# Unread full-row products on TensorE in the last tile's scan block and the gate block, with a SiLU and two heads' decays issued earlier

### What is the reference?

```python
# SSD, per head
y     = scores @ xdt + (C @ S) * exp(cum)
S_new = S * exp(cum[-1]) + (B * w_end).T @ xdt
# gated DeltaNet, per head
u     = triangular_solve(lower, rhs)
o     = (q k^T * decay) @ u + (q * exp(cum)) @ S
S_new = S * exp(last) + (k * exp(last - cum)).T @ u
# gates
y = rmsnorm(y * silu(z)) * g        # SSD, two groups of 384 columns
o = rmsnorm(o) * g * silu(z)        # DeltaNet, per head of 128
x = x + concat(attention, y, o) @ w_out
```

### What was edited?

A helper issues products of a 128 x 128 matrix of ones with the identity, repeated to 512 or 256 columns, into a PSUM bank that nobody reads afterwards. They stand in some waits of TensorE in both blocks, at the end of each block's program on TensorE, and one of 256 columns ahead of each of the 24 narrow updates. ScalarE does the SiLU of the last tile's z and the decays of DeltaNet heads 0 and 1 after its SSD decays, ahead of its wait for the transposed SSD state; before, they stood behind that. The store of the last DeltaNet head's sample states is issued at the start of the second block, ahead of the loads of the projection weights on the same queue.

```diff
+def keep_busy(pe, sb, bank, times, width=512):
+    for _ in range(times):
+        pe.matmul(bank[:, 0:width], sb["ones"][:, :], bc(sb["ident"][:, :].unsqueeze(1), [P, width // P, P]),
+                  start=True, stop=True)
...
# scans_tail, sync
-            for h in range(HC):
+            for h in range(HC - 1):
                 sp.wait_ge(d["upd_out"], 2 * h + 2)
                 sp.dma_start(dram["gdn_sample"][0, :, h].rearrange("b k v -> k b v"), st_smp[:, :, h, :]).then_inc(saved, 16)
...
# scans_tail, tensor, ssd()
                 pe.wait_ge(s["own_ready"], 1)
+                pe.wait_ge(d["y_read"], 1)
+                keep_busy(pe, sb, flat(c_ps[0]), 3)
                 pe.wait_ge(s["intra_out"], 1)
                 for x in range(12):
...
                     if x >= 4:
                         pe.wait_ge(s["upd_out"], x - 3)
+                    keep_busy(pe, sb, flat(e_ps[x % 4]), 1, 256)
                     pe.matmul(e_ps[x % 4][:, :, :], xdtw[rows, P * q:P * (q + 1)], b_own[rows, q // 3, :, :],
                               start=True, stop=True).then_inc(s["upd"], 1)
+                pe.wait_ge(s["upd_out"], 9)
+                keep_busy(pe, sb, flat(e_ps[0]), 2)
                 pe.wait_ge(s["upd_out"], 12)
...
# scans_tail, tensor, delta()
                 last.then_inc(d["o_done"], 1)
                 yield
+                pe.wait_ge(s["upd_out"], 12)
+                keep_busy(pe, sb, flat(e_ps[0]), 3)
                 pe.wait_ge(d["o_out"], 1)
...
+                    keep_busy(pe, sb, flat((*a_ps, *c_ps)[x % 4]), 1, 256)
                     pe.matmul((*a_ps, *c_ps)[x % 4][:, :, :], wk[rows, h, :], u_own[rows, h, :, :],
                               start=True, stop=True).then_inc(d["upd"], 1)
+                keep_busy(pe, sb, flat(e_ps[0]), 4)
...
# scans_tail, scalar, ssd(), behind the 48 SSD decays
+                act.wait_ge(tg["z_tail"], 32)
+                act.activation(z_tail[:, 0:2 * DBm], z_tail[:, 0:2 * DBm], ACT.Silu).then_inc(tg["silu"], 1)
+                act.wait_ge(kq_used, HC)
+                decay_states(0)
+                decay_states(1)
                 act.wait_ge(s["sT_turned"], 1)
...
# scans_tail, scalar, delta()
-                act.wait_ge(kq_used, HC)
-                for h in range(HC):
-                    for b in range(DB):
-                        act.activation(st_smp[:, b, h, :], st_smp[:, b, h, :], ACT.Copy, scale=sb["el"][:, 5 + b, 12 + h:13 + h]
-                                       ).then_inc(d["decayed"], 1)
-                act.wait_ge(tg["z_tail"], 32)
-                act.activation(z_tail[:, 0:2 * DBm], z_tail[:, 0:2 * DBm], ACT.Silu).then_inc(tg["silu"], 1)
+                for h in range(2, HC):
+                    decay_states(h)
...
# gate_and_norm, sync
+            sp.dma_start(dram["gdn_sample"][0, :, HC - 1].rearrange("b k v -> k b v"), sample_states(sb)[:, :, HC - 1, :]
+                         ).then_inc(sb["states_saved"], 16)
             for q in range(PARTS):
...
# gate_and_norm, tensor
                 if i >= 2:
+                    if i > 2:
+                        pe.wait_ge(s["out"], 3 * i - 7)
+                    keep_busy(pe, sb, ps[3 * i % 8][:, :, :].rearrange("p a b -> p (a b)"), (2, 5, 5)[i - 2])
                     pe.wait_ge(s["normed"], i - 1)
...
+            pe.wait_ge(s["out"], 8)
+            keep_busy(pe, sb, ps[7][:, :, :].rearrange("p a b -> p (a b)"), 3)
```

More of the change, by code:

```diff
@@ L1766, in _, with decay_states @@
         def _(act):
+            def decay_states(h):
+                for b in range(DB):
+                    act.activation(st_smp[:, b, h, :], st_smp[:, b, h, :], ACT.Copy, scale=sb["el"][:, 5 + b, 12 + h:13 + h]
+                                   ).then_inc(d["decayed"], 1)
             def ssd():
```

### What did one profiled run look like?

The page is one execution under the profiler, slowest core; times in us unless marked ns, Lnnn a source line. Parts: engine busy times, 40 slices in busy tenths (PEclk is TensorE's granted clock), DMA queues, the critical chain, the costliest instruction groups (busy, mean ns, idle before and its releaser), DMA issues. The chain is left out here.

```text
span 3015.1 us, 50167 instructions
## 1 busy us (share of the span) xinstructions
PE 2846.5 (94%) x20343; PEld 2652.2 (88%) x20343; DVE 2326.9 (77%) x2969; ACT 1179.4 (39%) x1796; POOL 658.0 (22%) x450
## 2 busy tenths in 40 slices
PE   7999999999985888879998999999999999999998
PEld 6947889999864787658888999999999999999998
DVE  6149997996845665568868898989888888888887
ACT  4331222223843111663235555555555333333332
POOL 4553344683631442422410000000000000000000
PEclk9999999999996999869999999999999999999999
DMA  5543334687954010374434666666668765555543
GB/s 194 147 135 93 91 114 118 197 286 221 340 190 138 1 43 1 99 212 123 136 120 134 183 193 185 195 184 202 188 200 278 264 209 201 197 171 196 190 155 108
DMA packets 503428, 499.73 MB, mean 166 GB/s; under 512 B 33834, under 2 KB 438986, under 8 KB 501301
## 3 DMA queue, kind: packets, MB, share of 16 engines
q1 hardware_dynamic: 464336, 423.53, 46.0%
q0 software_dynamic: 12928, 42.02, 3.9%
q10 hardware_dynamic: 25936, 30.98, 3.0%
HBM read 381.13 MB, written 116.52 MB: 165 GB/s over the span
## 5 line engine op out<-in xcount | busy, mean ns | idle before, releaser
L3779 PE MATMUL om_ps<-om_hc,om_ring 128*128 128x272 f32 x5376 | 681.1, 290 | 9.3 <-issue 7.7
L3779 PEld LDWEIGHTS om_ps<-om_hc,om_ring 128*128 128x128 f32 x5376 | 680.0, 189 | 10.4 <-issue 7.8
L3796 PE MATMUL om_ps<-om_hc,om_ring 128*128 128x272 f32 x5376 | 680.6, 289 | 3.8 <-DVE om_ring L3828 3.0
L3796 PEld LDWEIGHTS om_ps<-om_hc,om_ring 128*128 128x128 f32 x5376 | 679.7, 189 | 4.7 <-DVE om_ring L3828 3.6
L4029 ACT ACTIVATE om_ring<-om_late 128x1024 fp32r<-128x1024 f32 x301 | 318.7, 1059 | 384.9 <-PE om_ps L3796 265.0
L3828 DVE TENSOR_TENSOR om_ring<-om_late,om_ring 128x1024 fp32r<-128x1024 f32 x301 | 366.0, 1220 | 72.0 <-ACT om_ring L4029 71.7
L598 PEld LDWEIGHTS pm_ps<-h,w_ring 128*128 128x128 f32 x2688 | 350.3, 190 | 14.7 <-issue 14.6
L598 PE MATMUL pm_ps<-h,w_ring 128*128 128x280 f32 x2688 | 354.9, 293 | 5.1 <-issue 4.1
L538 POOL TENSOR_TENSOR w_ring<-w_raw,w_ring 128x1024 fp32r<-128x1024 f32 (+2 forms) x102 | 233.1, 2308 | 285.0 <-ACT w_ring L641 284.8
L4029 ACT ACTIVATE om_ring<-om_raw 128x1024 fp32r<-128x1024 f32 x155 | 164.1, 1059 | 202.6 <-PE om_ps L3796 122.6
L624 PE MATMUL pm_ps<-w_ring,h 128*128 128x512 f32 (+2 forms) x1152 | 237.9, 365 | 2.7 <-PEq L2791 2.7
(11 more groups left out here) (607 smaller groups left out, 3926.8 us busy)
## 6 DMA issues: line engine op xcount, KB each, us to landing
hid_scratch<-om_x SPq DMA_DIRECT2D x64, 952.0 KB, 7.4
om_hc<-hid_scratch SPq DMA_DIRECT2D x56, 1088.0 KB, 11.5
w_raw<-in_w_in SPq DMA_DIRECT2D x112, 512.0 KB, 3.8
om_late<-in_w_up SPq DMA_DIRECT2D x85, 512.0 KB, 4.9
om_late<-in_w_down SPq DMA_DIRECT2D x85, 512.0 KB, 5.2
om_raw<-in_w_up SPq DMA_DIRECT2D x43, 512.0 KB, 5.1
om_raw<-in_w_down SPq DMA_DIRECT2D x43, 512.0 KB, 5.3
ao_raw<-in_w_out SPq DMA_DIRECT2D x32, 384.0 KB, 3.9
```

Source lines behind the costliest of these rows:

```text
L3779: last = pe.matmul(ps[:, bank_of(q, idx), 0:HM], f32r(ring[:, n % SLOTS, a, P * k:P * (k + 1)]), f32r(hc[:, c, b, k, :]), start=(idx in (0 ...
L3796: last = pe.matmul(ps[:, bank_of(q, idx) + i, 0:HM], w, f32r(hc[:, slot, b, GJ * half + j, :]), start=(idx in (0, 1, 3) and j == a == b == 0),
```

### What were the times without the change?

| what | value |
|---|---|
| time, median of 3 | 3023.45 us (3023.38 to 3030.76) |
| profiled execution, its own time | 3017.14 us |
| its span in the profile | 3015.1 us |
| TensorE busy | 2846.5 us (94%) |
| VectorE busy | 2326.9 us (77%) |
| ScalarE busy | 1179.4 us (39%) |
| mean granted TensorE clock | 0.966 |

### Did it help?

New time over old: 1.0097, so slower.

The change made the kernel slower: 3057.68 us median (3049.49 to 3065.71, 5 runs) against 3029.01 us (3023.38 to 3033.59, 5 runs) for the kernel before; the ratio is 1.0097, with a 95% interval of 1.0076 to 1.0119. The profiled execution took 3059.32 us, its span is 3057.3 us, and the mean granted clock 0.970.

A forecast was written before the change was run, and what follows sets the result against it. The prediction took the two blocks as chains across engines, with VectorE pacing the updates: -7.5 us for the last tile's block, +2.5 gate block, -1.5 projection, net -6.5 us, giving 3016.5 us, range 3009 to 3025 us.

The forecast's parts named there:

- The fillers hold the clock up: In the last tile's block: 128-row fillers were expected to hold up TensorE's clock, which had been 0.50 with only narrow products left.
- VectorE then paces the updates: In both update loops: VectorE, no longer idle 0.42 us per pair, sets the pace, giving back 12 x 0.42 = 5.0 us.
- ScalarE's decays stay mostly off the path: In the update loops: 48 decays take 14.11 us, 1.18 us per update; two heads done ahead keep them mostly off the path.
- The products between the loops halve: Between the update loops: one group took 2.92 us at the low clock; with the similar group behind it, about 2.5 us saved.
- GpSimd's multiply goes off the path: At the end of the last tile's block: the multiply, late because the SiLU came last, leaves the path, about 1 us saved.
- The gate block takes 2.5 us more: In the gate block: the moved store ahead of ScalarE's weights and three fillers last on TensorE add an estimated 2.5 us.
- The projection's first products take 1.5 us less: At the projection's start: the first 60 products, 10.16 us, shorten at a high clock but VectorE feeds them, 1.5 us less.
- The way to the other side: Clock stays 0.50 from before the fillers, 24 add about 0.4 us each, kernel about 3032 us; slower by over 0.3%: 0.07.

### Why was the prediction wrong?

The prediction was 3016.5 us, 6.5 us less than before; the kernel became 0.97% slower. The main cause: the 24 fillers inside the two update loops stand between products that had run side by side. A product of rows 0 to 31 and its neighbour of rows 32 to 63 share the array, and both were done in 1.70 us at the clock of 0.50. With a 128-row filler ahead of each, a product runs alone: 1.05 us for it and 0.63 us for the filler, so 3.36 us per pair at the clock of 1.00. Each loop became 8.4 us longer by that, which is 16.8 us of the 28.3 us by which the touched stretch, from the last tile's transposes to the projection's first product, grew (59.5 to 87.8 us). With the same filler columns put in one piece ahead of each pair, a pair with its filler took 2.11 us, and 14.9 us of the 28.3 us came back (ratio 1.0046 instead of 1.0097). With the order alone changed in the kernel before, so that neighbours had the same rows, and no filler at all, each product between such neighbours took 1.70 us, a loop took 18.4 us instead of 11.9 us, and the kernel became slower by a ratio of 1.0075. With all fillers left out and the other moves kept, the ratio was 0.9998 (0.9979 to 1.0016): the loss comes with the fillers.

One pass of 512 columns took about 0.85 us at 0.50, of 32 rows as of 128; a product, which is two passes, took 1.70 us alone, and two on different rows took 1.70 us too. The Trainium skill says this in "TensorE: Matmul & The Clock Gate" (Why this matters for your kernels): a product of 32 rows alone takes as long as one of 128, and the gain of small products is that those on different row groups run concurrently. The traces agree, by the numbers just given.

The rest of a pair's 3.36 us lies at the changes between heights. Two passes of 512 columns follow each other in 2 x 0.43 us among fillers, but took 1.05 us between fillers of another height, and the two of 256 columns took 0.63 us, where half of a 512-column filler is 0.43 us. That is 0.39 us for each update and its filler. The Trainium skill says in "TensorEngine Tiling (Array Packing)" (Key Properties) that changing the tiling mode drains the engine. The gap fits that, but no run here separates a drain from another cause. With one filler per pair there are half as many such changes, so of the 1.25 us that a pair got back there, an estimated 0.39 us is theirs, and 0.86 us is the second product beside the first.

Point by point:

- *The fillers hold the clock up.* Right in the loops: 1.00 there instead of 0.50. The first three came too late to keep it, though. The clock was at 0.50 from 1284 us on, and they began at 1286.41 us and took 4.86 us.
- *VectorE then paces the updates, and 0.42 us of idle time per pair comes back, 5.0 us in all.* This is the step that failed. It took the idle time for an effect of the clock alone and gave the fillers inside the loop no time at the high clock. A loop became 8.4 us longer (20.3 instead of 11.9 us), and TensorE set its pace. With no fillers in the loops VectorE did pace them, 0.61 us per update and 8.9 us per loop: the step holds only for products that stay paired.
- *ScalarE's decays stay mostly off the path.* Right: in both loops VectorE waited for TensorE alone.
- *The products between the loops halve, about 2.5 us.* They did (2.92 to 1.60 us and 2.79 to 1.51 us), but the gain did not reach the path: five fillers stand beside them, and from the last addition of the first loop to the first product of the second it is 7.9 us instead of 8.3 us.
- *GpSimd's multiply goes off the path, about 1 us.* Right: with the moves alone the block is 0.9 us shorter.
- *The gate block takes 2.5 us more.* The direction was right, the size too small: 4.9 us. With the moves alone it was 1.2 us; the fillers add 3.7 us. A 512-column filler takes 0.86 us at the high clock, so the five ahead of the fourth tile's transposes and the five ahead of the last tile's hold these up, and with three more at the end TensorE stops 2.4 us after ScalarE.
- *The projection's first products take 1.5 us less.* 2.45 us less (10.16 to 7.71 us).
- *The way to the other side: the clock stays at 0.50, a filler in the loops adds 0.4 us, and the kernel takes 3032 us.* The side was right and the condition wrong: the loss came at the high clock. The price was too low even there, 0.63 us for a filler between products.

The fillers outside the loops cost time too; no run tried them one by one. In the changed kernel the stretch before the first update is 5.2 us longer than before, the end of the first block 1.7 us (TensorE goes on for 2.9 us after VectorE's last addition), the gate block 4.9 us, of which 1.2 us come with the moves, and between the loops it is 0.3 us shorter; with the loops' 16.8 us that is the 28.3 us. Without the loops' fillers the stretch took 70.5 us, against 59.8 us with the moves alone. These 10.7 us are a net: the loops were 6.1 us shorter there (8.9 and 9.0 us instead of 12.0 us each), and the fillers outside cost 16.8 us, namely 4.5 us before the first update, 3.3 us between the loops, 5.3 us at the end of the block and 3.7 us in the gate block. Those behind the loops cost more than in the changed kernel, as the clock had fallen to 0.50 in the loops: the four at the block's end took 6.1 us instead of 3.7 us. For the changed stretch and the projection's first products the sum is 23.4 + 4.9 - 2.45 = 25.9 us, inside the 23 to 36 us that the interval of the ratio gives.

### What carries over to other kernels?

Before filling a loop with work that nobody reads, ask how its products get their pace: where neighbours use different rows, two of them here took the time of one, and a 128-row product between them took that away. A filler ahead of a whole group of such products did less harm than one between them, but no arrangement tried here beat the kernel without fillers. Price a filler from a row of the same type and width, at both clocks, and place it only where the wait is longer than that.

### What did the runs show that was not expected?

Two narrow products that share the array hide much of what the low clock costs: VectorE lost only 0.42 us per pair to a clock of 0.50, or 2.5 us per loop. With the fillers taken out of the loops, and the clock at 1.00 for more than half of each, a loop took 8.9 us instead of 11.9 us. At 1.00, a pair of 32-row products took about 1.05 us between 128-row ones, the same as one product alone there. And a loop of only 32-row products that began at 1.00 did not keep that clock: its mean was 0.85 over 8.9 us, with TensorE shown busy throughout.
